# Chunk MLP values: 512 moving weight columns in place of 256, over two rounds of token tiles

### What is the reference?

```python
def chunk_mlp_mixer(xn, w_in, g_v, w_s, b_s, w_out):
    uv = jax.nn.gelu(xn @ w_in)            # w_in: 1024 x 4096
    u, v = jnp.split(uv, 2, axis=-1)       # v: 2048 columns
    v = layernorm(v, g_v)
    ...                                    # causal mix of v's rows inside chunks of 128 tokens
    out = (u * sv.reshape(B, S, MLP_INNER)) @ w_out
    return out, v
```

### Which lines change?

The values' columns go in four groups of 512 in place of eight of 256, so that the 1,728 matmuls of 256 columns become 864 of 512. A finished tile fills a whole PSUM bank. A weight unit is still 512 KB, now a quarter of K by 512 columns. A round of five or four tiles goes through all four quarters, each quarter for all tiles of the round; the second round needs the same quarters again, and they are loaded and split a second time: 32 units in place of 16. The banks go round by eight over all 36 tiles, the row sums move from bank 4 to bank 7, and the spread of the norm's factors to banks 6, 7 and 0. VectorE's and ScalarE's instructions of the stage halve in number and double in width.

```diff
--- before.py
+++ after.py
@@ -90,8 +90,10 @@
 W_HEADS = WeightPhase(W_GATES, H, [2, 0, 1, 2, 0, 2, 1, 0], [3, 2, 3, 3, 3, 2, 4, 3])
 HEAD_V_BANK = [0, 1, 2, 3, 4, 5, 0, 1, 2]
 HEAD_O_BANK = 3
-V_GROUPS = NF // 2
-W_BV = WeightPhase(W_HEADS, 1, [2 - u % 3 for u in range(2 * V_GROUPS)], [3] * (2 * V_GROUPS))
+V_GROUPS = NF // 4
+V_PARTS = 4
+V_UNITS = V_GROUPS * 2 * V_PARTS
+W_BV = WeightPhase(W_HEADS, 1, [2 - u % 3 for u in range(V_UNITS - 4)] + [0, 1, 0, 2], [3] * (V_UNITS - 4) + [2, 3, 2, 3])
 W_BU = WeightPhase(W_BV, NF // 4, [1, 0, 2, 0], [3, 2, 3, 2])
 W_BO = WeightPhase(W_BU, KD // 2, [1, 2, 0, 2], [3, 2, 3, 2])
 
@@ -99,8 +101,8 @@
 
 
 V_ROUNDS = [range(0, 5), range(5, NT)]
-V_BANK = [0, 1, 2, 3, 4, 5, 6, 7, 4]
-VW = 2 * P
+VW = 4 * P
+SPREAD_BANKS = [6, 7, 0]
 
 GATE_STEPS = [(0, 0, 2), (0, 0, 3), (0, 0, 4), (0, 1, 0), (1, 0, 7)]
 
@@ -523,6 +525,10 @@
 
             return ap.rearrange("p (c t) -> p c t", c=TPG)
 
+        def widest(t):
+
+            return t[:, :, :].rearrange("p (k a) n -> p k (a n)", a=4)
+
         def wide(t):
 
             return t[:, :, :].rearrange("p (k a) n -> p k (a n)", a=2)
@@ -683,10 +689,11 @@
 
             sp.wait_ge(left_lo, POS_LAYER)
             b_in = b_w_in[0].rearrange("(k p) n -> p k n", p=P)
-            for u in range(2 * V_GROUPS):
+            for u in range(V_UNITS):
+                k, group = u % V_PARTS, u // (2 * V_PARTS)
                 sp.wait_ge(split, W_BV.count(0, u, -1))
-                sp.dma_start(wide(w_raw[W_BV.raw(u)]), b_in[:, KH * (u % 2):KH * (u % 2 + 1),
-                                                            INNER + u // 2 * VW:INNER + (u // 2 + 1) * VW])\
+                sp.dma_start(widest(w_raw[W_BV.raw(u)]),
+                             b_in[:, 2 * k:2 * k + 2, INNER + group * VW:INNER + (group + 1) * VW])\
                     .then_inc(raw_loaded[W_BV.raw(u)], 16)
             sp.wait_ge(r_root, NG)
             sp.dma_start(rstd_kept, rstd_b[0:1, :]).then_inc(b_rstd_kept, 16)
@@ -890,7 +897,7 @@
             split_unit(W_BV, 0, 0, (prod_mm[P4], 4 * (N_FFN - 1)))
             split_unit(W_BV, 0, 1, (d_mm[0], N_DOWN * (N_FFN - 1) + 2 * KD + KH))
             split_unit(W_BV, 0, 2, (d_mm[0], N_DOWN * N_FFN))
-            for u in range(3, 2 * V_GROUPS):
+            for u in range(3, V_UNITS):
                 split_unit(W_BV, 0, u)
             with pool.Fori(0, NF // 4) as i:
                 for u in range(4):
@@ -938,10 +945,10 @@
                               lambda k: tok(xn_lo[:, k, :], g), True, True, g == 0 if frees is None else frees,
                               None if norm is None else ready)
 
-            def spread_all(g, b=7):
+            def spread_all(g):
 
                 pe.wait_ge(b_diag, 1)
-                pe.matmul(bank(b - g), ones[:, :], vs[:, g * TPG:(g + 1) * TPG, NF - 1, :], start=True, stop=True)\
+                pe.matmul(bank(SPREAD_BANKS[g]), ones[:, :], vs[:, g * TPG:(g + 1) * TPG, NF - 1, :], start=True, stop=True)\
                     .then_inc(r_sum, 1)
 
             def row_sums(groups, last):
@@ -949,7 +956,7 @@
                 for g in groups:
                     pe.wait_ge(summed, NG + g + 1)
                     for c in range(TPG * g, TPG * (g + 1)):
-                        ins = pe.matmul(ps[4][:, VW + c:VW + c + 1], rstd_b[:, c * P:(c + 1) * P], ones[:, 0:1],
+                        ins = pe.matmul(ps[7][:, c:c + 1], rstd_b[:, c * P:(c + 1) * P], ones[:, 0:1],
                                         start=True, stop=True)
                 if last:
                     ins.then_inc(y_sum, 1)
@@ -1394,51 +1401,48 @@
             ffn(0, 1, lambda b: pe.wait_ge(wd_add, 6 + 24 * H - 6 + b + 1))
 
 
-            def v_half(group, tiles_, h, begins=None):
-
-                u = 2 * group + h
-                pe.wait_ge(split, W_BV.count(0, u, 1))
-                for c in tiles_:
-                    if h == 0:
-                        b = V_BANK[c]
-                        if c == NT - 1:
-                            pe.wait_ge(bv_gelu, NT * group + V_BANK.index(b) + 1)
-                        elif group == 0:
-                            pe.wait_ge(d_add[0], N_DOWN * N_FFN + b + 1)
-                        else:
-                            pe.wait_ge(bv_gelu, NT * (group - 1) + max(t for t in range(NT) if V_BANK[t] == b) + 1)
-                        if group == 1 and b >= 5:
-                            pe.wait_ge(r_root, 8 - b)
-                    for k in range(KH):
-                        kk = KH * h + k
-                        if group == 0:
-                            pe.wait_ge(n_lo, lo_done(2, c // TPG, kk))
-                        for m, (x, w) in enumerate(((xn_hi, w_hi), (xn_lo, w_hi), (xn_hi, w_lo))):
-                            ins = pe.matmul(bank(V_BANK[c], VW), x[:, kk, c * P:(c + 1) * P],
-                                            wide(w[W_BV.slots[u]])[:, k, :], start=(kk == 0 and m == 0),
-                                            stop=(kk == KD - 1 and m == 2))
-                            if c == begins and k == 0 and m == 0:
-                                ins.then_inc(used, 1)
-                    if h == 1:
-                        ins.then_inc(bv_mm, 1)
+            def v_product(group, c, part, u, begins):
+
+                n = NT * group + c
+                b = n % 8
+                if part == 0:
+                    if n < 8:
+                        pe.wait_ge(d_add[0], N_DOWN * N_FFN + b + 1)
+                    else:
+                        pe.wait_ge(bv_gelu, n - 8 + 1)
+                    if n == 7:
+                        pe.wait_ge(y_root, 1)
+                    if group == 1 and b in SPREAD_BANKS:
+                        pe.wait_ge(r_root, SPREAD_BANKS.index(b) + 1)
+                for k in range(2):
+                    kk = 2 * part + k
+                    if group == 0:
+                        pe.wait_ge(n_lo, lo_done(2, c // TPG, kk))
+                    for m, (x, w) in enumerate(((xn_hi, w_hi), (xn_lo, w_hi), (xn_hi, w_lo))):
+                        ins = pe.matmul(bank(b, VW), x[:, kk, c * P:(c + 1) * P],
+                                        widest(w[W_BV.slots[u]])[:, k, :], start=(kk == 0 and m == 0),
+                                        stop=(kk == KD - 1 and m == 2))
+                        if begins and k == 0 and m == 0:
+                            ins.then_inc(used, 1)
+                if part == V_PARTS - 1:
+                    ins.then_inc(bv_mm, 1)
 
             for group in range(V_GROUPS):
-                v_half(group, V_ROUNDS[0], 0, 0)
-                if group == 1:
-                    for g in range(NG):
-                        spread_all(g)
-                v_half(group, V_ROUNDS[0], 1)
-                if group == 0:
-                    v_half(group, [5, 6], 0)
-                    row_sums(range(2), False)
-                    v_half(group, [7], 0)
-                    row_sums([2], True)
-                    v_half(group, [5, 6, 7], 1)
-                    v_half(group, [8], 0)
-                    v_half(group, [8], 1, 8)
-                else:
-                    v_half(group, V_ROUNDS[1], 0)
-                    v_half(group, V_ROUNDS[1], 1, V_ROUNDS[1][0])
+                for rnd, tiles_ in enumerate(V_ROUNDS):
+                    for part in range(V_PARTS):
+                        u = (2 * group + rnd) * V_PARTS + part
+                        if group == 0 and rnd == 0 and part == V_PARTS - 1:
+                            pe.wait_ge(d_add[0], N_DOWN * N_FFN + 7 + 1)
+                            row_sums(range(2), False)
+                        if group == 1 and rnd == 0 and part == 1:
+                            pe.wait_ge(bv_gelu, NT)
+                            for g in range(NG):
+                                spread_all(g)
+                        pe.wait_ge(split, W_BV.count(0, u, 1))
+                        for c in tiles_:
+                            v_product(group, c, part, u, c == tiles_[0])
+                            if group == 0 and part == V_PARTS - 1 and c == 1:
+                                row_sums([2], True)
 
             def u_piece(i, n):
 
@@ -1452,7 +1456,7 @@
 
             for n in range(6):
 
-                pe.wait_ge(bv_gelu, NT * (V_GROUPS - 1) + max(t for t in range(NT) if V_BANK[t] == n) + 1)
+                pe.wait_ge(bv_gelu, max(t for t in range(NT * V_GROUPS) if t % 8 == n) + 1)
                 u_piece(0, n)
                 if n == 3:
                     pe.wait_ge(b_loaded, 16 * (1 + DEC_B))
@@ -1591,7 +1595,7 @@
                     if k == KD - 1:
                         act.activation(sq_late[:, g, :, :], tok(xT[:, :, :], g), ACT.Square).then_inc(squared, 1)
                 act.wait_ge(y_sum, 1)
-                act.activation(r_tok[:, :], ps[4][:, VW:VW + NT], ACT.Sqrt, bias=eps_t[:, :], scale=1.0 / D)\
+                act.activation(r_tok[:, :], ps[7][:, 0:NT], ACT.Sqrt, bias=eps_t[:, :], scale=1.0 / D)\
```

(30 more changed lines are left out.)

### Where does the old version spend its time?

How to read it: one execution, slowest core, us unless ns; L and a number is a source line. 1 busy time by engine, 2 the same in 40 slices (tenths; PEclk the granted TensorE clock), 3 DMA queues, 4 the chain that set the end, 5 groups by cost and what they waited for, 6 DMA issues and landing times.

```text
span 2751.4 us, 48581 instructions
## 1 busy us (share of the span) xinstructions
PE 2724.9 (99%) x18582; PEld 2691.7 (98%) x18582; DVE 1498.0 (54%) x2864; ACT 735.7 (27%) x1482; POOL 1119.6 (41%) x731
## 2 busy tenths in 40 slices
PE   9999999999999999999999999999999999999999
PEld 8999999999999999999999999999999999999998
DVE  4546272985555555556411565600575555555557
ACT  5302021542222222224311311300532222222225
POOL 4232323234444444444433134434254444444441
PEclk9999999999999999999999999999999999999999
DMA  3231212101111111111111211111111111111112
GB/s 109 74 88 49 64 48 71 56 24 47 46 46 46 46 46 46 46 46 53 47 39 32 63 54 46 34 44 38 46 33 45 46 46 46 46 46 46 46 46 88
DMA packets 188209, 139.39 MB, mean 51 GB/s; under 512 B 6899, under 2 KB 176715, under 8 KB 188108
## 3 DMA queue, kind: packets, MB, share of 16 engines
q1 hardware_dynamic: 188108, 137.96, 16.7%
HBM read 127.32 MB, written 10.62 MB: 50 GB/s over the span
## 4 chain that ended last, share of the span: by engine, by line
PE 90%; DVE 6%; ACT 3%; issue 1%; POOL 0%; DMA 0%; SPq 0%; ACTq 0%; DVEq 0%; POOLq 0%
PE ps L1285 33%; PE ps L925 22%; PE ps L1342 18%; PE ps L1417 7%; PE ps L1102 4%; PE ps L1480 1%; DVE xs_lo L2489 1%; DVE p_lo L2732 1%; PE ps L1526 1%; DVE xn_lo L2116 1%; PE ps L1197 1%; PE ps L1199 0%; DVE num L2363 0%; PE ps L1188 0%; ACT xs_hi L1736 0%
## 5 line engine op out<-in xcount | busy, mean ns | idle before, releaser
L1285 PE MATMUL ps<-xs_hi,w_lo 128*128 128x288 f32 x2496 | 740.0, 296 | 0.0
L1285 PE MATMUL ps<-xs_hi,w_hi 128*128 128x288 f32 x2496 | 738.9, 296 | 0.5 <-issue 0.5
L1285 PE MATMUL ps<-xs_lo,w_hi 128*128 128x288 f32 x2496 | 727.8, 292 | 0.0
L848 POOL TENSOR_TENSOR w_lo<-w_raw,w_hi 128x512 fp32r<-128x512 f32 x304 | 403.8, 1330 | 572.7 <-ACT w_hi L1724 572.7
L822 POOL TENSOR_TENSOR w_hi<-w_raw,ones 128x1024 fp32r<-128x1024 f32 x80 | 198.8, 2485 | 739.0 <-PE ps L925 459.6
L1285 PEld LDWEIGHTS ps<-xs_lo,w_hi 128*128 128x128 f32 x2496 | 475.8, 191 | 0.3
L1285 PEld LDWEIGHTS ps<-xs_hi,w_hi 128*128 128x128 f32 x2496 | 468.9, 188 | 1.4 <-issue 1.1
L1285 PEld LDWEIGHTS ps<-xs_hi,w_lo 128*128 128x128 f32 x2496 | 467.7, 187 | 0.0
L1724 ACT ACTIVATE w_hi<-w_raw 128x512 fp32r<-128x512 f32 x304 | 190.5, 630 | 780.4 <-POOL w_raw L874 244.5
L2472 DVE TENSOR_TENSOR xT<-xT,ps 128x384 f32<-128x384 f32 x528 | 285.8, 552 | 192.6 <-PE ps L1342 186.6
L1342 PE MATMUL ps<-hg_hi,w_hi 128*128 128x384 f32 x1008 | 339.0, 336 | 3.5 <-DVE hg_lo L2464 3.5
(11 more groups left out here) (336 smaller groups left out, 4898.2 us busy)
## 6 DMA issues: line engine op xcount, KB each, us to landing
w_raw<-in_f_w_gu_dram SPq DMA_DIRECT2D x88, 512.0 KB, 3.8
w_raw<-in_f_w_down_dram SPq DMA_DIRECT2D x44, 512.0 KB, 3.5
w_raw<-in_b_w_in_dram SPq DMA_DIRECT2D x32, 512.0 KB, 4.0
w_raw<-in_a_w_in_dram SPq DMA_DIRECT2D x24, 512.0 KB, 4.5
w_raw<-in_b_w_out_dram SPq DMA_DIRECT2D x16, 512.0 KB, 4.0
out_dram<-y_out SPq DMA_DIRECT2D x9, 512.0 KB
x_in<-in_x_prompt_dram SPq DMA_DIRECT2D x8, 512.0 KB, 6.2
c_nat<-in_state_C_dram SPq DMA_DIRECT2D x8, 512.0 KB, 8.2
```

The costliest lines, as they stand in the source:

```text
L848: nc.gpsimd.tensor_tensor(left(layer, w_lo, pos), src, left(layer, w_hi, pos).bitcast(F32), ALU.subtract).then_inc(left_lo, 1)
L1285: ins = pe.matmul(out, left(layer, w, pos)[:, k, :], r[:, s, x, k, :], start=(first and k == 0 and m == 0), stop=(last_one and k == KH - 1 ...
```

### How long did it take before?

| what | value |
|---|---|
| time, median of 3 runs | 2755.29 us (2755.22 to 2755.95) |
| profiled execution: its own time, and the span of its trace | 2753.45 us, 2751.4 us |
| busy: PE, PEld, DVE, POOL, ACT | 99%, 98%, 54%, 41%, 27% |
| granted TensorE clock | 1.0 of full speed |
| matmuls of the changed line (L1417) | 1,728, first start 1309.7 us, last start 1516.9 us |

### What was predicted before the run?

The prediction took TensorE's back-to-back matmuls to bound the values' stage. Wider matmuls would save 2.8 us and doubled loads and splits cost nothing; it forecast 2752.0 us, a little below that sum, range 2746.5 to 2755.5.

### Did it help?

Run time stayed within half a per cent, up by 0.26%.

The changed kernel takes 2762.35 us (median) against 2755.29 us: a ratio of 1.0026, 95% interval 1.0017 to 1.0036, about 7 us slower. The forecast was 2752.0 us with a range of 2746.5 to 2755.5. In the profiled executions the span goes from 2751.4 to 2759.7 us.

What follows compares the result with a forecast made beforehand.

Steps and rivals of the forecast that it cites:

- the doubled loading and splitting stays off the path: Values' stage: GpSimd spends 2.40 + 2.43 us a unit, TensorE 6.9 or 5.5 us, so TensorE would not be delayed.
- the pace of 512 columns: Values' matmuls: 230.1 ns each, extrapolated; 864 take 198.8 us against 201.6 us for 1,728 of 256 columns, 2.8 us fewer.
- a fixed price of about 3 ns: Values' matmuls: cost per matmul independent of width, left over after 0.443 ns a column from 256 to 384 columns.
- The way to the slower side: Values' stage: splits at 6.2 us make 16 units 0.7 us late each, giving 2763.5 us; slower by over 0.2%: chance 0.07.

### Why was the prediction wrong?

The prediction made the matmuls of 512 columns 2.8 us cheaper in all, and held that twice as many loads and splits would not show in the time. Both steps failed: the gain was nothing, and the splits cost about 7 us, which turned a forecast gain into a loss.

The main cause of the slower kernel is that GpSimd's splits now run while VectorE computes the low part of the normed tokens, and make VectorE late. Those twelve VectorE instructions take 16.88 us in place of 8.28, the sums of squares come late, TensorE waits 3.35 us for them, and its granted clock falls behind the wait, where 12 matmuls run at the lower level (1.2 GHz): together 6.3 us of the stage. Another 0.7 us lies behind the stage, up to the first mixing matmul, and is still there with the splits held (28.0 us in place of 27.3). With two splits merely held until VectorE was done, nothing left out, the kernel took 2756.02 us against 2755.23 of the kernel before (all its 21 runs), where the change had taken 2762.35. With most of the same two splits left out it took 2756.30 us. And the old kernel with four more GpSimd passes put into the same microseconds, their results not used, took 2767.51 us, without any of the change.

The step that failed was "the doubled loading and splitting stays off the path". It was argued from rates: a split takes 4.83 us, TensorE spends 5.5 to 6.9 us on a unit. That part held; TensorE never waited for a weight in this stage. Two other things were missed. A unit of a quarter of K is consumed by five tiles in seven microseconds where the old one was held for all nine, so a slot comes free early and the split of the fourth unit moves from 1337.54 to 1319.29 us, into a stretch in which VectorE is never idle. And a GpSimd pass is not free for VectorE: beside it single VectorE instructions of 0.61 us last up to 2.76. The trace before the change had both warnings: GpSimd waited 19.59 us for TensorE just there, and beside its one pass in VectorE's twelve instructions one of them took 2453 ns.

The traces fit a lock, not a shared rate: of the twelve after the change seven last 0.61 us, and five last 2.46 to 2.76 us, one for each of the five GpSimd passes (2.42 to 2.66 us) that run beside them. The Trainium skill, page "SBUF — State Buffer", section "Who interferes with whom", says that a VectorE instruction with two SBUF inputs contends with a GpSimd instruction that reads SBUF; it calls the ports that the two engines share an exclusive lock and says, there of VectorE's two-port modes, that whoever issues first keeps them for the whole instruction while the other is fully blocked. These traces agree: the low parts (two inputs from SBUF) grow to 2.76 us, while six additions with one input in PSUM, beside a GpSimd pass, follow each other by 0.47 us (2.86 us in all), as three do with no pass beside them (1.47 us in all).

The other step was the pace of 512 columns, 230.1 ns, carried on from 256 and 384. It measured 233.3 ns, twice the 256 columns' 116.7, so the 2.8 us of gain were 0.0. The straight line through the two widths put a fixed price of about 3 ns on a matmul, and that did not hold at 512. That the gain is nothing is shown apart from the loss: with the two splits held back the stage took 207.0 us against 207.2 before the change. The Trainium skill, page "TensorE: Matmul & The Clock Gate", section "Wait — 56ns, not 53.3ns?", gives one column per cycle at 2.4 GHz plus about 2.5 ns from one matmul to the next, 215.7 ns at 512. The traces here, of fp32r operands with a weight load before each matmul, show 233.3 ns at the full granted clock, and the measurement decides. What sets the 1.094 cycles per column (233.3 ns at 2.4 GHz) was not tried and stays open.

The way to the slower side that the prediction named, splits that come too late for TensorE, gave 2763.5 us, near the measured time, but it is not what happened: no trace shows TensorE waiting for a split in this stage. That its time is near is luck.

Open: what the fall of the clock costs by itself. By the rows it is 2.4 us on the 12 matmuls (5.33 us in place of 2.91) and about 0.8 us on the small ones before them, but no run spares it alone. Filling the first wait with matmuls kept the clock up there, but TensorE then waited 3.6 us at the next sum and the kernel took 2765.51 us.

### What carries over to other kernels?

Where a change lets an engine finish with a buffer earlier, ask what that sets off: a slot that comes free sooner moves the next producer's work, and it may land beside an engine that it blocks. Work of GpSimd beside VectorE instructions with two SBUF inputs is to be counted on both engines, pass by pass, not by busy shares; here two waits on semaphores, which held two splits back, gave back 6.3 us (2762.35 to 2756.02). And where the stage is already one matmul after the other, take the pace of a wider matmul as proportional to its columns (116.7 ns at 256, 233.3 at 512 here) until a trace shows it cheaper.

### What did the runs show of the hardware that was not expected?

A matmul of fp32r operands with its own weight load came every 116.7 ns at 256 columns, 173.4 at 384 and 233.3 at 512, all at the full granted clock: there is next to no fixed price to save by width. After a wait of 3.35 us, 12 matmuls of 512 columns ran about 0.43 us apart, and those behind them 0.23 us apart again; in the kernel with the wait filled the later wait of 3.6 us was followed by about nine slow ones. Beside each GpSimd pass one VectorE instruction with two SBUF inputs was held up to the end of the pass (2.46 to 2.76 us), and the others kept their 0.61 us. The hold-up between GpSimd and VectorE goes both ways: in the kernel with the splits held back a GpSimd pass of 2.4 us lasted 3.86 us beside VectorE's sums.
